# Opening a dense feed-forward by token halves instead of by whole transposed tiles

## The chip, the cores and the metric

The kernel runs on one core of a Trainium2 chip. The metric is the device time of one execution in microseconds (us). Three runs of the kernel before gave 2145.64, 2147.93 and 2148.13 us, median 2147.93 us.

## The reference, cut to what matters

The reference is two transformer blocks on 256 tokens of width 1024. The first has two layers of attention with a short convolution and a mixture of 32 experts. The second has four dense feed-forward networks (two per layer), with a pooling mixer in its first layer and a sparse attention in its second. The change touches the dense feed-forwards only:

```python
def rms_norm(x, g):
    xf = x.astype(jnp.float32)
    y = xf * lax.rsqrt(jnp.mean(xf * xf, axis=-1, keepdims=True) + EPS)
    return (y * g.astype(jnp.float32)).astype(x.dtype)

def swiglu(x, w_gate, w_up, w_down):
    return (jax.nn.silu(x @ w_gate) * (x @ w_up)) @ w_down

    f = swiglu(rms_norm(x, g[0]), ffn_w_gate[i, 0], ffn_w_up[i, 0], ffn_w_down[i, 0])
    x = x + 0.5 * rms_norm(f, g[1])
```

`w_gate` and `w_up` are 1024 by 2816, `w_down` is 2816 by 1024, everything is float32.

## The kernel before, in words

The program is written out by hand for each engine, with semaphores between them; each engine does its instructions in the order in which they are written. The stages run one after the other: mix0, moe0, mix1, moe1, final, ffn00, pool, ffn01, ffn10, nsa, ffn11. The four stages whose names begin with ffn are the dense feed-forwards.

The two halves of the tokens, 128 each, are the tiles t = 0 and t = 1 of `x`. A stage may begin on a tile when the stage before has finished it (semaphore `x_ready`, once for each tile).

Float32 products are made of float32r pieces. A matrix W becomes a high part, W rounded to float32r, and a low part, W minus the high part; ACT makes the high part (function `high`, L1397), DVE the low part (function `low`, L1911). So does the input h: `hT_high` and `hT_low`. A product h W is then three sums: h high by W high, h high by W low, h low by W high. The float32r matmul holds 128 by 128 weights and streams token columns.

A feed-forward works through 11 blocks of 256 hidden columns. For each block PE forms the gate and up sums and multiplies the gated hidden values with `w_down` into PSUM. Block 0 is the opening, in `first_sums`; the others are in `wide_sums` (L1124) and `down` (L1138). The opening in the kernel before goes like this:

- PE transposes `x`, eight 128 by 128 pieces for tile 0 when its `x_ready` comes, then eight for tile 1 (`transpose_x`, L761). The results of both tiles lie side by side in PSUM banks 4 to 7, and a bank is announced (`hT_psum`) only when tile 1's pieces are in it too.
- ACT squares tile 0 of `x` for the norm (L1639), then takes banks 4 and 6 with the norm's gain to `hT_high`, four activations of 256 columns (L1644). DVE takes banks 5 and 7 in the same way (L2310). Then ACT squares tile 1 (L1649), and DVE makes `hT_low`, eight operations of 256 columns (L2317).
- PE forms the gate sums: 32 matmuls with h high (16 by W high, 16 by W low) and 16 with h low, all of 256 columns (L1111). A small product spreads the norm's factor (L1152). Then it forms the up sums in the same way.

The norm's factor itself is applied to the sums later, so PE does not wait for it at the start.

Of the kernel before, what the change touches and what calls it, by code (L numbers as in the profile page):

```python
# [14 lines left out]
P = 128  # L15
SEQ, D = 256, 1024
TT = SEQ // P
# [111 lines left out]
def build(nc, a, out, stages):  # L129
    ctx = ExitStack()  # L130
    with ctx:
# [595 lines left out]
        def _(pe):  # L727
# [363 lines left out]
                nc.switch_bb(f"no_more{l}")  # L1091

            def ffn(name):
                def products():
                    return ((0, hT_high), (1, hT_high), (0, hT_low))

                def split_cols(b, kind, part):
                    return split[:, buffer_of(b, kind), part, :].rearrange("p (k n) -> p k n", k=KT)

                def first_sums(kind):  # L1100

                    pe.wait_ge(S.w_low, w.to(S.w_low))
                    for n_, (part, hx) in enumerate(products()):
                        if kind == "gate" and n_ == 2:
                            pe.wait_ge(S.hT_low, w.to(S.hT_low))
                        for k in range(KT):
                            if kind == "gate" and n_ == 0 and k % 2 == 0:
                                odd = (k // 2) % 2
                                pe.wait_ge(S.hT_odd if odd else S.hT_even, w.to(S.hT_odd if odd else S.hT_even))
                            for ft in range(2):  # L1110
                                last = pe.matmul(PS[:, 2 * (kind == "up") + ft, 0:SEQ],  # L1111
                                                 split_cols(0, kind, part)[:, k, ft * P:(ft + 1) * P], hx[:, k, :],
                                                 start=(n_ == 0 and k == 0), stop=(n_ == 2 and k == KT - 1))
                    last.then_inc(S.ffn_used, 1)

                def wide_sums(b, kind):

                    bank = 4 + 2 * (b % 2) + (kind == "up")
                    pe.wait_ge(S.w_low, w.to(S.w_low))
                    for ft in range(2):  # L1120
                        n_ = 0
                        for part, hx in products():
                            for k in range(KT):
                                last = pe.matmul(PS[:, bank, ft * SEQ:(ft + 1) * SEQ],  # L1124
                                                 split_cols(b, kind, part)[:, k, ft * P:(ft + 1) * P],
                                                 hx[:, k, :], start=(n_ == 0), stop=(n_ == 3 * KT - 1))
                                n_ += 1
                    last.then_inc(S.ffn_used, 1)

                def down(b):  # L1130
                    pe.wait_ge(S.w_low, w.to(S.w_low))
                    pe.wait_ge(S.ffn_h, w.to(S.ffn_h))
                    for t in range(TT):
                        for c in range(2):
                            for ft in range(2):
                                for hpart, part in ((0, 0), (0, 1), (1, 0)):
                                    wv = split[:, buffer_of(b, "down"), part, :].rearrange("p (k n) -> p k n", k=2)
                                    last = pe.matmul(PS[:, 2 * t + c, :], ffn_hid[:, b % 2, hpart, ft, t * P:(t + 1) * P],  # L1138
                                                     wv[:, ft, c * 512:(c + 1) * 512],
                                                     start=(b == 0 and ft == hpart == part == 0),  # L1140
                                                     stop=(b == BLOCKS - 1 and ft == hpart == 1),
                                                     skip_group_check=True)
                            if b == BLOCKS - 1:
                                last.then_inc(S.f_done, 1)
                    if b < BLOCKS - 1:
                        last.then_inc(S.ffn_used, 1)

                transpose_x(name, 4)
                first_sums("gate")
                pe.wait_ge(S.diag_made, w.to(S.diag_made))  # L1150
                for t in range(TT):
                    last = pe.matmul(PS[:, 4, t * P:(t + 1) * P], ones, FB.sF[:, t, 0:P], start=True, stop=True)  # L1152
                last.then_inc(S.r_wide, 1)
                first_sums("up")
                wide_sums(1, "gate")
                wide_sums(1, "up")
                down(0)
                with pe.Fori(0, 2) as p:
                    w.enter(p, {S.w_low: 12, S.ffn_h: 4})
                    for b in range(1, 5):  # L1160
                        wide_sums(b + 1, "gate")
                        wide_sums(b + 1, "up")
                        down(b)
                    w.leave(2)
                wide_sums(10, "gate")
                wide_sums(10, "up")
                down(9)
                down(10)
                w.past(S.w_high, 3 * BLOCKS)
                for k in range(LOADS["ffn"]):  # L1170
                    w.past(S.loaded[n[0] % RING], 16)
                    n[0] += 1
# [218 lines left out]
        def _(act):  # L1391
# [244 lines left out]
            def ffn(name, following):  # L1636
                gain = FFN_GAIN[name]
                x_now()
                act.activation(FB.junk, x[:, 0, :], ACT.Square, accum_out=ss[:, 0:1]).then_inc(S.act_step, 1)  # L1639
                act.wait_ge(S.act_step, w.to(S.act_step))  # L1640
                for b in (0, 2):
                    act.wait_ge(S.hT_psum, w.to(S.hT_psum))
                    for k in range(2):
                        i = act.activation(hT_high[:, 2 * b + k, :], PS[:, 4 + b, k * SEQ:(k + 1) * SEQ], ACT.Copy,  # L1644
                                           scale=gT[:, gain, 2 * b + k:2 * b + k + 1])
                    i.then_inc(S.hT_even, 1)
                    w.past(S.hT_psum)
                x_now()
                act.activation(FB.junk, x[:, 1, :], ACT.Square, accum_out=ss[:, 1:2]).then_inc(S.act_step, 1)  # L1649
                act.wait_ge(S.act_step, w.to(S.act_step))  # L1650
                roots(root, ss, D, S.root_ready)

                def silu(b):
                    act.wait_ge(S.ffn_gated, w.to(S.ffn_gated))
                    flat = FB.sF.rearrange("p a b -> p (a b)")
                    act.activation(flat, flat, ACT.Silu).then_inc(S.ffn_silu, 1)

                def follow(b):

                    act.wait_ge(S.ffn_used, w.to(S.ffn_used))  # L1660
                    high(name, b + 1, "gate" if b else "up")
                    silu(b)
                    act.wait_ge(S.ffn_used, w.to(S.ffn_used))
                    if b:
                        high(name, b + 1, "up")
                        act.wait_ge(S.ffn_used, w.to(S.ffn_used))
                    high(name, b, "down")

                high(name, 1, "gate")
                follow(0)  # L1670
                per = {S.ffn_used: 12, S.ffn_gated: 4}
                per.update({S.loaded[r]: 16 for r in range(RING)})
                with act.Fori(0, 2) as p:
                    w.enter(p, per)
                    for b in range(1, 5):
                        follow(b)
                    w.leave(2)
                follow(9)
                act.wait_ge(S.ffn_used, w.to(S.ffn_used))
                high(name, 10, "down")  # L1680
                silu(10)
                table_for_roots()
                counted[0] = first_slot(name) + LOADS["ffn"]
                act.wait_ge(S.ffn_used, w.to(S.ffn_used, 2))
                if following[:3] == "ffn":
                    first_high(following)
                post(lambda t: r_square[:, t:t + 1])
# [150 lines left out]
        def _(v):  # L1838
# [465 lines left out]

            def ffn(name, following):
                gain = FFN_GAIN[name]
                for b in (1, 3):
                    v.wait_ge(S.hT_psum, w.to(S.hT_psum, 2))
                    for k in range(2):
                        i = v.tensor_scalar(hT_high[:, 2 * b + k, :], PS[:, 4 + b, k * SEQ:(k + 1) * SEQ],  # L2310
                                            gT[:, gain, 2 * b + k:2 * b + k + 1], None, ALU.mult)
                    i.then_inc(S.hT_odd, 1)
                w.past(S.hT_odd, 2)
# [276 lines left out]
```

## Time and profile before

| | |
|---|---|
| median of 3 runs | 2147.93 us |
| the profiled execution | 2145.97 us |
| its span (first to last instruction) | 2144.1 us |
| PE busy | 2062.1 us, 96% of the span |
| DVE, ACT busy | 848.9 us, 677.4 us |
| mean granted clock of PE | 0.983 of 2.4 GHz |
| chain that ended last, by engine | PE 82%, DMA 12%, DVE 4%, ACT 1% |
| first float32r sums of the four openings (L1111) | start 1146.5 to 1959.8 us |

The median stands 1.96 us above the profiled execution. A timeline row gives start, duration, engine, line, operation, output and inputs, and how many instructions are merged; the brackets at its end hold the idle time before it and who ended it. A clock of 0.5 is 1.2 GHz, one of 1.00 is 2.4 GHz.

### The profile page before, as it was taken

To read this page: it belongs to the slowest core of one execution; us is meant where nothing else is said; L and a number is where in the kernel's file an instruction comes from. 1 tells how busy PE (TensorE), PEld (TensorE's weight loads), DVE (VectorE), ACT (ScalarE), POOL (GpSimd) and SP (SyncE) were. 2 spreads that over 40 slices of the span, in tenths; PEclk is the share of its full clock that TensorE was granted. 3 is DMA by queue.
4 is the path that set the end of the run, shared out by engine and by line. 5 is a ranking of instruction groups with operands and counts; after the bars stand their busy time and mean duration, and the time that the engine had idled before them with its cause. 6 is when DMAs were issued, how large, how long until landed. Compare 5 with 4: busy or idle time off the path is not lost.

```text
span 2144.1 us, 29006 instructions
## 1 busy us (share of the span) xinstructions
PE 2062.1 (96%) x12249; PEld 1429.7 (67%) x12249; DVE 848.9 (40%) x1225; ACT 677.4 (32%) x956; POOL 16.2 (1%) x29
## 2 busy tenths in 40 slices
PE   8999999999999999999998999899999999999998
PEld 7854444444497444444447998799989974657997
DVE  6831111111475111111116555555475541465554
ACT  5421111111352111111115333433353331463333
POOL 2000000000000000000000000000000000000000
PEclk9999999999999999999999999899999999899999
DMA  8589999999748999999998625444555344404620
GB/s 272 237 377 428 429 428 428 429 427 429 298 158 357 425 428 428 427 430 428 428 424 318 233 100 202 181 161 154 187 195 198 138 169 155 159 1 158 236 98 20
DMA packets 117391, 599.08 MB, mean 279 GB/s; under 512 B 6259, under 2 KB 21835, under 8 KB 92732
## 3 DMA queue, kind: packets, MB, share of 16 engines
q1 hardware_dynamic: 115170, 592.01, 68.7%
q0 software_dynamic: 1888, 5.78, 1.0%
q8 instruction: 64, 1.05, 0.2%
q14 instruction: 19, 0.16, 0.0%
q10 hardware_dynamic: 250, 0.08, 0.0%
HBM read 596.80 MB, written 1.05 MB: 279 GB/s over the span
## 4 chain that ended last, share of the span: by engine, by line
PE 82%; DMA 12%; DVE 4%; ACT 1%; issue 1%; SPq 0%; DVEq 0%; ACTq 0%
PE PS L1124 21%; PE PS L971 16%; PE PS L1138 11%; PE PS L984 8%; DMA ring<-in_w_expert_up 6%; DMA work<-in_w_expert_up 4%; PE PS L958 4%; PE PS L1212 3%; PE PS L817 3%; PE PS L1111 2%; PE PS L994 2%; PE PS L869 2%; PE PS L1365 1%; DMA ring<-in_ffn_w_up 1%; DVE x L1887 1%; PE PS L1011 1%
## 5 line engine op out<-in xcount | busy, mean ns | idle before, releaser
L1397 ACT ACTIVATE split<-ring 128x2048 fp32r<-128x2048 f32 x132 | 253.3, 1921 | 424.9 <-PE PS L1124 268.5
L1911 DVE TENSOR_TENSOR split<-ring,split 128x2048 fp32r<-128x2048 f32 x132 | 302.4, 2293 | 178.6 <-ACT split L1397 173.3
L1124 PE MATMUL PS<-hT_high,split 128*128 128x256 f32 x2560 | 329.1, 281 | 0.0
L1124 PEld LDWEIGHTS PS<-hT_high,split 128*128 128x128 f32 x2560 | 316.5, 189 | 2.8
L971 PE MATMUL PS<-ring,xs 128*64 128x512 f32 x1344 | 301.8, 604 | 16.4 <-DMA ring<-in_w_expert_up 16.4
L1138 PE MATMUL PS<-split,ffn_hid 128*128 128x512 f32 x1056 | 246.9, 390 | 0.0
L971 PEld LDWEIGHTS PS<-ring,xs 128*64 128x64 f32 x1344 | 99.3, 139 | 213.0 <-issue 201.5
L984 PE MATMUL PS<-ring,work 128*64 128x512 f32 x672 | 226.6, 595 | 0.0
L1138 PEld LDWEIGHTS PS<-split,ffn_hid 128*128 128x128 f32 x1056 | 195.5, 188 | 39.0
L2175 DVE TENSOR_TENSOR work<-PS,work 128x512 f32<-128x512 f32 x32 | 22.1, 692 | 396.3 <-PE PS L971 396.3
L1124 PE MATMUL PS<-hT_low,split 128*128 128x256 f32 x1280 | 178.3, 282 | 0.0
L2181 DVE SCALAR_TENSOR_TENSOR y_low<-PS,work,y_high 128x512 fp32r<-128x512 f32 x64 | 48.0, 751 | 307.1 <-ACT y_high L1598 307.1
L1124 PEld LDWEIGHTS PS<-hT_low,split 128*128 128x128 f32 x1280 | 163.6, 189 | 0.0
L971 PE MATMUL PS<-work,xs 128*64 128x512 f32 x704 | 155.1, 593 | 4.8 <-DMA work<-in_w_expert_up 4.8
L984 PE MATMUL PS<-work 128*64 128x512 f32 x352 | 155.7, 595 | 0.0
L1397 ACT ACTIVATE work<-PS 128x512 f32<-128x512 f32 (+1 forms) x65 | 40.0, 618 | 299.6 <-PE PS L1011 283.9
L984 PEld LDWEIGHTS PS<-ring,work 128*64 128x64 f32 x672 | 68.5, 137 | 82.4 <-issue 80.0
L971 PEld LDWEIGHTS PS<-work,xs 128*64 128x64 f32 x704 | 52.6, 137 | 104.6 <-issue 104.6
L958 PE MATMUL PS<-work,hp 128*128 128x128 f32 x1024 | 119.7, 275 | 0.4 <-DVE work L2154 0.4
L958 PEld LDWEIGHTS PS<-work,hp 128*128 128x128 f32 x1024 | 116.8, 192 | 1.3 <-issue 1.3
L1598 ACT ACTIVATE y_high<-PS,work 128x512 fp32r<-128x512 f32 x64 | 44.0, 687 | 186.2 <-PE PS L984 186.2
L984 PEld LDWEIGHTS PS<-work 128*64 128x64 f32 x352 | 46.4, 137 | 49.0 <-issue 47.8
(309 smaller groups left out, 2002.6 us busy)
## 6 DMA issues: line engine op xcount, KB each, us to landing
ring<-in_w_expert_gate SPq DMA_DIRECT2D x44, 2048.0 KB, 26.0
ring<-in_w_expert_down SPq DMA_DIRECT2D x42, 2048.0 KB, 29.2
ring<-in_w_expert_up SPq DMA_DIRECT2D x40, 2048.0 KB, 25.8
work<-in_w_expert_up SPq DMA_DIRECT2D x24, 2048.0 KB, 25.8
work<-in_w_expert_down SPq DMA_DIRECT2D x22, 2048.0 KB, 26.9
work<-in_w_expert_gate SPq DMA_DIRECT2D x20, 2048.0 KB, 26.4
ring<-in_ffn_w_gate SPq DMA_DIRECT2D x20, 2048.0 KB, 8.3
ring<-in_ffn_w_up SPq DMA_DIRECT2D x20, 2048.0 KB, 8.7
```

The costliest lines, as they stand in the source:

```text
L817: last = pe.matmul(PS[:, bank, (c % 2) * SEQ:(c % 2 + 1) * SEQ], wv[:, k, c * P:(c + 1) * P], hx[:, k, :], start=(n_ == 0 and k == 0), sto ...
L869: last = pe.matmul(PS[:, bank + h, :], src[:, c, t * P:(t + 1) * P], wv[:, c, h * 512:(h + 1) * 512], start=(n_ == 0 and c == 0), stop=(n_ ...
L958: last = pe.matmul(PS[:, 6 + b, (k % 4) * P:(k % 4 + 1) * P], hp[:, t, k * P:(k + 1) * P], EB.OH[:, t, :], start=(t == 0), stop=(t == 1))
L971: last = pe.matmul(PS[e * CAP:(e + 1) * CAP, bank, :], xs[:, k, e * CAP:(e + 1) * CAP], slot_of(slots[e], KT)[:, k, :], start=(k == 0), st ...
L984: last = pe.matmul(PS[e * CAP:(e + 1) * CAP, 6 + c, :], EB.hT[:, k, e * CAP:(e + 1) * CAP], slot_of(slots[e], 4)[:, k, c * 512:(c + 1) * 512],
L1124: last = pe.matmul(PS[:, bank, ft * SEQ:(ft + 1) * SEQ], split_cols(b, kind, part)[:, k, ft * P:(ft + 1) * P], hx[:, k, :], start=(n_ == 0 ...
L1138: last = pe.matmul(PS[:, 2 * t + c, :], ffn_hid[:, b % 2, hpart, ft, t * P:(t + 1) * P], wv[:, ft, c * 512:(c + 1) * 512], start=(b == 0 a ...
L1212: last = pe.matmul(PS[:, banks[t], offs[t]:offs[t] + width], hT[:, k, t * P:(t + 1) * P], wv[:, k, :], start=(k == 0), stop=(k == KT - 1))
L1397: return act.activation(o, i, ACT.Copy)
L1598: act.activation(y_high[:, c, :], PS[:, 6 + c, :], ACT.Copy, scale=EB.gs[:, 0:1]).then_inc(s.y_high, 1)
L1911: v.tensor_tensor(at[:, 1], src, at[:, 0], ALU.subtract).then_inc(S.w_low, 1)
L2181: v.scalar_tensor_tensor(y_low[:, c, :], PS[:, 6 + c, :], EB.gs[:, 0:1], y_high[:, c, :], ALU.mult, ALU.subtract).then_inc(s.y_made, 1)
```

## The change

PE's opening is rewritten for all four feed-forwards. `turn(t)` transposes one tile and announces each bank as soon as that tile is in it. The gate sums with h high are made for tile 0 alone (128 columns) and then for tile 1 alone. The sums with h low, for gate and up, come last. ACT takes the four banks of tile 0 by itself, before it squares tile 0; the second tile is shared by ACT and DVE as before, 128 columns at a time. In the diff, `w` counts what each engine has waited for, and `w.past` steps over a count.

```diff
--- before.py
+++ after.py
@@ -1091,27 +1091,62 @@
                 nc.switch_bb(f"no_more{l}")
 
             def ffn(name):
+                made = stages.index(name) - 1
+
                 def products():
                     return ((0, hT_high), (1, hT_high), (0, hT_low))
 
                 def split_cols(b, kind, part):
                     return split[:, buffer_of(b, kind), part, :].rearrange("p (k n) -> p k n", k=KT)
 
-                def first_sums(kind):
-
+                def turn(t):
+
+                    pe.wait_ge(S.x_ready, TT * made + t + 1)
+                    for k in range(KT):
+                        last = pe.transpose(PS[:, 4 + k // 2, (k % 2) * SEQ + t * P:(k % 2) * SEQ + (t + 1) * P],
+                                            x[:, t, k * P:(k + 1) * P], ident)
+                        if k % 2:
+                            last.then_inc(S.hT_psum, 1)
+
+                def sums(kind, part, hx, tokens=slice(0, SEQ), first=False, last_part=False, arrived=None):
+
+                    for k in range(KT):
+                        if arrived is not None and k % 2 == 0:
+                            arrived(k)
+                        for ft in range(2):
+                            last = pe.matmul(PS[:, 2 * (kind == "up") + ft, tokens],
+                                             split_cols(0, kind, part)[:, k, ft * P:(ft + 1) * P], hx[:, k, tokens],
+                                             start=(first and k == 0), stop=(last_part and k == KT - 1), skip_group_check=True)
+                    return last
+
+                def first_tile_taken(k):
+                    pe.wait_ge(S.act_took, w.to(S.act_took))
+
+                def second_tile_taken(k):
+                    odd = (k // 2) % 2
+                    pe.wait_ge(S.hT_odd if odd else S.hT_even, w.to(S.hT_odd if odd else S.hT_even))
+
+                def open_sums():
+
+                    one, two = slice(0, P), slice(P, SEQ)
+                    turn(0)
+                    pe.wait_ge(S.w_high, w.to(S.w_high))
+                    sums("gate", 0, hT_high, one, first=True, arrived=first_tile_taken)
+                    turn(1)
                     pe.wait_ge(S.w_low, w.to(S.w_low))
-                    for n_, (part, hx) in enumerate(products()):
-                        if kind == "gate" and n_ == 2:
-                            pe.wait_ge(S.hT_low, w.to(S.hT_low))
-                        for k in range(KT):
-                            if kind == "gate" and n_ == 0 and k % 2 == 0:
-                                odd = (k // 2) % 2
-                                pe.wait_ge(S.hT_odd if odd else S.hT_even, w.to(S.hT_odd if odd else S.hT_even))
-                            for ft in range(2):
-                                last = pe.matmul(PS[:, 2 * (kind == "up") + ft, 0:SEQ],
-                                                 split_cols(0, kind, part)[:, k, ft * P:(ft + 1) * P], hx[:, k, :],
-                                                 start=(n_ == 0 and k == 0), stop=(n_ == 2 and k == KT - 1))
-                    last.then_inc(S.ffn_used, 1)
+                    sums("gate", 1, hT_high, one)
+                    sums("gate", 0, hT_high, two, arrived=second_tile_taken)
+                    sums("gate", 1, hT_high, two)
+                    pe.wait_ge(S.w_low, w.to(S.w_low))
+                    sums("up", 0, hT_high, first=True)
+                    sums("up", 1, hT_high)
+                    pe.wait_ge(S.hT_low, w.to(S.hT_low))
+                    sums("gate", 0, hT_low, last_part=True).then_inc(S.ffn_used, 1)
+                    pe.wait_ge(S.diag_made, w.to(S.diag_made))
+                    for t in range(TT):
+                        last = pe.matmul(PS[:, 4, t * P:(t + 1) * P], ones, FB.sF[:, t, 0:P], start=True, stop=True)
+                    last.then_inc(S.r_wide, 1)
+                    sums("up", 0, hT_low, last_part=True).then_inc(S.ffn_used, 1)
 
                 def wide_sums(b, kind):
 
@@ -1145,13 +1180,7 @@
                     if b < BLOCKS - 1:
                         last.then_inc(S.ffn_used, 1)
 
-                transpose_x(name, 4)
-                first_sums("gate")
-                pe.wait_ge(S.diag_made, w.to(S.diag_made))
-                for t in range(TT):
-                    last = pe.matmul(PS[:, 4, t * P:(t + 1) * P], ones, FB.sF[:, t, 0:P], start=True, stop=True)
-                last.then_inc(S.r_wide, 1)
-                first_sums("up")
+                open_sums()
                 wide_sums(1, "gate")
                 wide_sums(1, "up")
                 down(0)
@@ -1166,7 +1195,7 @@
                 wide_sums(10, "up")
                 down(9)
                 down(10)
-                w.past(S.w_high, 3 * BLOCKS)
+                w.past(S.w_high, 3 * BLOCKS - 1)
                 for k in range(LOADS["ffn"]):
                     w.past(S.loaded[n[0] % RING], 16)
                     n[0] += 1
@@ -1636,12 +1665,18 @@
             def ffn(name, following):
                 gain = FFN_GAIN[name]
                 x_now()
+                for b in range(4):
+                    act.wait_ge(S.hT_psum, w.to(S.hT_psum))
+                    for k in range(2):
+                        i = act.activation(hT_high[:, 2 * b + k, 0:P], PS[:, 4 + b, k * SEQ:k * SEQ + P], ACT.Copy,
+                                           scale=gT[:, gain, 2 * b + k:2 * b + k + 1])
+                    i.then_inc(S.act_took, 1)
                 act.activation(FB.junk, x[:, 0, :], ACT.Square, accum_out=ss[:, 0:1]).then_inc(S.act_step, 1)
                 act.wait_ge(S.act_step, w.to(S.act_step))
                 for b in (0, 2):
                     act.wait_ge(S.hT_psum, w.to(S.hT_psum))
                     for k in range(2):
-                        i = act.activation(hT_high[:, 2 * b + k, :], PS[:, 4 + b, k * SEQ:(k + 1) * SEQ], ACT.Copy,
+                        i = act.activation(hT_high[:, 2 * b + k, P:SEQ], PS[:, 4 + b, k * SEQ + P:(k + 1) * SEQ], ACT.Copy,
                                            scale=gT[:, gain, 2 * b + k:2 * b + k + 1])
                     i.then_inc(S.hT_even, 1)
                     w.past(S.hT_psum)
@@ -2304,10 +2339,12 @@
 
             def ffn(name, following):
                 gain = FFN_GAIN[name]
+                w.past(S.hT_psum, 4)
+                w.past(S.act_took, 4)
                 for b in (1, 3):
                     v.wait_ge(S.hT_psum, w.to(S.hT_psum, 2))
                     for k in range(2):
-                        i = v.tensor_scalar(hT_high[:, 2 * b + k, :], PS[:, 4 + b, k * SEQ:(k + 1) * SEQ],
+                        i = v.tensor_scalar(hT_high[:, 2 * b + k, P:SEQ], PS[:, 4 + b, k * SEQ + P:(k + 1) * SEQ],
                                             gT[:, gain, 2 * b + k:2 * b + k + 1], None, ALU.mult)
                     i.then_inc(S.hT_odd, 1)
                 w.past(S.hT_odd, 2)
```

PE's instructions from the end of moe1 on, in the opening of ffn00 (the other three openings are the same). First those of the kernel before:

```order
L761 MATMUL PS<-cst,x 128x128 x16
L1111 MATMUL PS<-hT_high,split 128x256 x32
L1111 MATMUL PS<-hT_low,split 128x256 x16
L1152 MATMUL PS<-work,cst 128x128 x2
L1111 MATMUL PS<-hT_high,split 128x256 x32
L1111 MATMUL PS<-hT_low,split 128x256 x16
L1124 MATMUL PS<-hT_high,split 128x256 x16
```

And those of the changed kernel at the same place (L1106 is the transpose in `turn`, L1117 the matmul in `sums`, L1147 the small product, L1159 `wide_sums`):

```order
L1106 MATMUL PS<-cst,x 128x128 x8
L1117 MATMUL PS<-hT_high,split 128x128 x16
L1106 MATMUL PS<-cst,x 128x128 x8
L1117 MATMUL PS<-hT_high,split 128x128 x48
L1117 MATMUL PS<-hT_high,split 128x256 x32
L1117 MATMUL PS<-hT_low,split 128x256 x16
L1147 MATMUL PS<-work,cst 128x128 x2
L1117 MATMUL PS<-hT_low,split 128x256 x16
L1159 MATMUL PS<-hT_high,split 128x256 x16
```

The 32 matmuls of 256 columns with which gate began have become 64 of 128 columns, 16 of them ahead of the second tile's transposes; gate's 16 sums with h low have moved behind the 32 of up.

ACT at the same place, in the kernel before:

```order
L1639 ACTIVATE work,small<-x 128x1024 [waits x_ready]
L1644 ACTIVATE hT_high<-PS,params 128x256 [waits hT_psum,act_step]
L1644 ACTIVATE hT_high<-PS,params 128x256
L1644 ACTIVATE hT_high<-PS,params 128x256 [waits hT_psum]
L1644 ACTIVATE hT_high<-PS,params 128x256
L1649 ACTIVATE work,small<-x 128x1024 [waits x_ready]
```

And in the changed kernel, from the third bank of the first tile on (L1671 takes the first tile, L1674 squares it, L1679 takes the second):

```order
L1671 ACTIVATE hT_high<-PS,params 128x128 [waits hT_psum]
L1671 ACTIVATE hT_high<-PS,params 128x128
L1671 ACTIVATE hT_high<-PS,params 128x128 [waits hT_psum]
L1671 ACTIVATE hT_high<-PS,params 128x128
L1674 ACTIVATE work,small<-x 128x1024
L1679 ACTIVATE hT_high<-PS,params 128x128 [waits hT_psum,act_step]
L1679 ACTIVATE hT_high<-PS,params 128x128
L1679 ACTIVATE hT_high<-PS,params 128x128 [waits hT_psum]
L1679 ACTIVATE hT_high<-PS,params 128x128
L1684 ACTIVATE work,small<-x 128x1024 [waits x_ready]
```

Eight takes of 128 columns stand ahead of the first squaring, and the four of the second tile have half the columns they had.

## Rows read from the trace of the kernel before

**Rows 1.** The page's first part: busy us, share of the span, instructions.

```profile
PE 2062.1 (96%) x12249; PEld 1429.7 (67%) x12249; DVE 848.9 (40%) x1225; ACT 677.4 (32%) x956; POOL 16.2 (1%) x29
```

**Rows 2.** Timeline, opening of ffn01: PE's transposes and first sums.

```profile
1367.00 1.97 PE L761 MATMUL PS<-cst,x 128*128 128x128 f32 x8 [4.17 <-DVE x L1887]
1369.78 1.97 PE L761 MATMUL PS<-cst,x 128*128 128x128 f32 x8 [0.81 <-DVE x L1887]
1371.55 5.17 PE L1111 MATMUL PS<-hT_high,split 128*128 128x256 f32 x32
```

**Rows 3.** Chain that ended last, ffn01: start us, us, what.

```profile
1369.78 1.97 PE PS L761 x8
1371.75 6.89 PE PS L1111 x48
1378.64 0.44 PE PS L1152 x4
1379.09 5.69 PE PS L1111 x48
```

**Rows 4.** Timeline, the other openings: PE's transposes in ffn00, ffn10, ffn11.

```profile
1143.02 3.68 PE L761 MATMUL PS<-cst,x 128*128 128x128 f32 x16 [7.05 <-DVE x L2554]
...
1562.70 1.97 PE L761 MATMUL PS<-cst,x 128*128 128x128 f32 x8 [4.01 <-DVE x L1887]
1565.67 1.97 PE L761 MATMUL PS<-cst,x 128*128 128x128 f32 x8 [1.00 <-DVE x L1887]
...
1944.30 1.04 PE L761 MATMUL PS<-cst,x 128*128 128x128 f32 x8
1947.55 1.97 PE L761 MATMUL PS<-cst,x 128*128 128x128 f32 x8 [2.21 <-DVE x L1887]
```

**Rows 5.** Chain that ended last: the first piece after the openings of ffn00, ffn10, ffn11.

```profile
1160.00 5.09 PE PS L1124 x43
...
1580.18 1.90 PE PS L1124 x16
...
1962.12 1.90 PE PS L1124 x16
```

**Rows 6.** Stretches: us, busy by engine, then PE's granted clock, DMA share, GB/s.

```profile
1148.50:1149.00 0.50, 0.50 (x5) 0.50 (x5) 0.50 (x2) 0.50 (x2) 0.00 (x0) 0.67 1.07 401
1374.00:1374.50 0.50, 0.50 (x6) 0.50 (x5) 0.50 (x2) 0.50 (x1) 0.00 (x0) 0.89 0.98 393
1568.50:1569.00 0.50, 0.50 (x5) 0.50 (x5) 0.46 (x3) 0.50 (x2) 0.00 (x0) 0.83 0.31 115
1947.50:1948.00 0.50, 0.45 (x2) 0.45 (x3) 0.00 (x0) 0.00 (x0) 0.00 (x0) 0.55 1.04 406
1950.50:1951.00 0.50, 0.50 (x5) 0.50 (x4) 0.50 (x2) 0.50 (x2) 0.00 (x0) 0.54 1.06 393
```

**Rows 7.** Narrow matmuls and weight loads (ns min/median/max): L1065 (moe router), L1111, L761.

```profile
109.23 3.65 PE L1065 MATMUL PS<-wr,hT 128*128 128x36 f32 x32
...
L1065 PEld LDWEIGHTS PS<-wr,hT x64: 188/192/192, 109.0 to 676.2; 128*128 128x128 f32 x64
L1065 PE MATMUL PS<-wr,hT x64: 193/279/279, 109.2 to 676.2; 128*128 128x36 f32 x64
...
L1111 PEld LDWEIGHTS PS<-hT_high,split x256: 187/188/338, 1146.5 to 1959.8; 128*128 128x128 f32 x128
...
L761 PEld LDWEIGHTS PS<-cst,x x8: 139/140/142, 1943.9 to 1945.0; 128*128 128x128 f32 x8
```

**Rows 8.** Groups by form: a plain float32 matmul of 128 columns.

```profile
L958 PE MATMUL PS<-work,hp 128*128 128x128 f32 x1024 | 119.7, 275 | 0.4 <-DVE work L2154 0.4
```

**Rows 9.** ACT and DVE: a PSUM take of 128 columns, ffn11's squaring, ffn01's h low.

```profile
L1551 ACT ACTIVATE oT_high<-PS,params 128x128 fp32r<-128x128 f32 x16 | 5.1, 385 | 0.0
...
1945.49 1.04 ACT L1639 ACTIVATE work<-x 128x1024 f32<-128x1024 f32 x1
...
1372.70 3.23 DVE L2317 SCALAR_TENSOR_TENSOR hT_low<-PS,params,hT_high 128x256 fp32r<-128x256 f32 x8
```

## The prediction

> **What bounds the kernel now.** I read the page's first part, then the chain that ended last around the four openings, then PE's timeline and granted clock there. PE is busy through nearly the whole span [rows 1], and once a feed-forward has begun, the chain runs on PE alone [rows 3]: whatever the opening takes longer or shorter, the end moves by it. The reader should see two things at the start of an opening. First, PE transposes tile 0 and then waits for tile 1: in ffn01 the second transposes begin 2.78 us after the first, with 0.81 us idle [rows 2]; in ffn10 it is 2.97 us and in ffn11 3.25 us, while in ffn00 all 16 transposes run in one piece [rows 4]. That gap is what the change can use. Second, PE's clock is at 1.2 GHz when an opening begins, because PE sat idle before, and rises to 2.4 GHz while the first sums run. From the stretches in which it changes [rows 6] (a mean of 0.67 means that 0.34 of the stretch was fast) the rises come at 1148.83, 1374.11, 1568.67 and 1950.96. Counted from where PE began to work without a gap [rows 2, 4] that is 5.8, 4.3, 3.0 and 3.4 us, mean 4.1. In ffn11 the first transposes still ran fast and the clock fell at 1947.55, after 2.21 us of idle.
>
> **The old path, as a check.** At full clock a transpose costs 0.11 us (eight in 1.04 us [rows 4], of which 0.27 is the length of the last one), a 256-column sum 5.69/48 = 0.1185, the small product 0.44 [rows 3]. From the second transposes on: 8 x 0.11 + 96 x 0.1185 + 0.44 = 12.70 us. A slow stretch does half the work, so half its length is added. ffn01: 12.70 + 4.3/2 = 14.85, against 15.00 in the chain [rows 3]. ffn10 gives 14.20 against 14.51, ffn11 14.40 against 14.57 [rows 4, 5]. The sum falls short by 0.2 us on average, which I add below.
>
> **What the change adds: 32 matmuls.** The 32 gate sums of 256 columns become 64 of 128 columns. This is the term that decides. Streaming half as many columns takes half the time, but each matmul loads its own 128 by 128 weights, and these loads double in number. No float32r matmul in the trace has fewer than 256 columns, so the price is bounded by neighbours.
>
> - Nearest: the router's matmuls stream only 36 columns over 128 by 128 weights, and still follow each other at (3.65 - 0.28)/31 = 0.109 us, 0.28 being the length of the last [rows 7]. Columns cannot be what they wait for. Their weight loads last 188 to 192 ns; the float32r loads of these sums last 187 to 188 ns, the same; the loads of transposes only 139 [rows 7]. So I take the float32r loads to be as slow as the router's: 0.109 us for a 128-column sum.
> - Below: if only columns counted. A 256-column sum spends 0.107 of its 0.1185 us on columns at 2.4 GHz; 0.053 + 0.012 = 0.065 us.
> - Just above: no cheaper than the 256-column sum, 0.1185 us.
> - Far above: as dear as a plain float32 matmul of 128 columns. Those take 119.7/1024 = 0.117 us a record [rows 8], and a float32 matmul leaves two records (the small product's two instructions leave four [rows 3]): 0.234 us.
>
> At 0.109 the halves cost 64 x 0.109 = 6.98 us where 32 x 0.1185 = 3.79 stood: 3.19 us more in each opening. Halving the columns saves almost nothing.
>
> The Trainium skill, "TensorE: Matmul & The Clock Gate", section "Back-to-back issue gap", gives about 81 ns for each 128-column matmul in a stream of weight loads and matmuls. By that figure 64 x 0.081 = 5.18 us would stand in each opening, 1.80 less, and the whole change would come to about -0.9 us instead of +6.3. The router row speaks against it; no run here shows the operation itself.
>
> **What it moves.** Tile 0's transposes and its 16 first sums now lie in the gap in which PE waited for tile 1. But PE takes its instructions in order, so tile 1's transposes stand behind those 16 sums. At 1.2 GHz these take 16 x 0.218 = 3.5 us and start some 1.7 us after the first transposes: they end 5.2 us in, or some 4 us in if the clock has risen meanwhile; tile 1 was ready after 2.8 to 3.3 us. The gap is filled, and overfilled.
>
> ACT's eight takes come at 5.1/16 = 0.32 us each [rows 9], 0.64 for a pair; four slow sums take 0.87, so PE does not wait for ACT while slow (at full clock four take 0.44, and it waits a little). ACT's squaring and tile 1's takes lie beside the 16 sums with W low that follow the second transposes: no cost, unless they need over 2.6 us from the start of those transposes.
>
> Moving h low to the end costs and saves nothing: in ffn01 DVE had it ready at 1372.70 + 3.23 = 1375.93 [rows 9], before the 32 sums ended at 1371.55 + 5.17 [rows 2], so there was no wait to remove; in its new place it has 4 us more. The up sums now end 2.4 us after gate's instead of 6.1, which brings ACT's and DVE's work on block 1 together; block 1's gate sums, 48 x 0.1185 = 5.7 us, cover that. If the cover were gone, `wide_sums` of block 1's up would wait. SP's and POOL's queues keep their order.
>
> **The sum.** At full clock the new opening is 16 x 0.11 + 64 x 0.109 + 64 x 0.1185 + 0.44 = 16.76 us from the first transposes, plus 0.2, plus half the slow stretch. PE now works without a gap from the first transposes, so I take the mean of the rows, 4.1 us: 16.76 + 0.2 + 2.05 = 19.0 us.
>
> - ffn00: 16.98 before (1143.02 to 1160.00) [rows 4, 5]: +2.0.
> - ffn01: 17.78 before (1367.00 to 1379.09 + 5.69 = 1384.78) [rows 2, 3]: +1.2.
> - ffn10: 17.48 before (1562.70 to 1580.18) [rows 4, 5]: +1.5.
> - ffn11: PE's first tile is long there, but ACT is at the end of nsa's work until 1945.49 [rows 9]. Eight takes and four last sums later it is 1948.5; then 8 x 0.11 + 48 x 0.109 + 64 x 0.1185 + 0.44 + 0.2 = 14.3 us, 1962.8, against 1962.12 [rows 5]. That is +0.7 if the sums keep the clock up, +2.4 if it falls as before for 3.4 us; in between, +1.6.
>
> Together +6.3 us. The profiled execution took 2145.97 us, 1.96 below the median; +6.3 is 2152.3 on the one and 2154.2 on the other. I forecast 2153 us.
>
> **The rivals.**
>
> 1. *The columns set the price*, not the weight loads. At 0.065 us each opening is 64 x 0.044 = 2.8 us shorter than in my sum: 6.3 - 11.2 = -4.9 us, 2142 us, faster. For it: weight loads overlap matmuls in every row here, and transposes load in 139 ns. Against: the router's 0.109. It decides from 0.109 - 6.3/256 = 0.084 us downward; the page's 81 ns lies just there and would give 2146 us. Chance 0.14 for both.
> 2. *Float32r below 256 columns runs as float32.* At 0.234 us: 64 x 0.125 x 4 = 32 us more, 2185 us. For it: every float32r matmul in this trace has at least 256 columns, so no row excludes it. Against: in the router's row the time does not follow the width either way, and no row shows a type losing its speed by its width. Chance 0.12.
> 3. *The clock rises sooner or later than I took.* At 3.0 us everywhere the sum falls by some 2 us, at 5.8 it grows by 3.4. This is a spread in my forecast, not another case.
> 4. *The change does not use the gap*, should ACT start on tile 0 late. Only in ffn11 is ACT busy; it is in the sum.
>
> **How the numbers follow.** My case has 0.74. Its own range, over clock and price (up to 0.1185 us, +2.4 in all), is 2149 to 2160. Adding the first rival, the range is 2141 to 2160; outside are the second rival and little else. A measurement tells 0.2%, 4.3 us, from no change. Of my case some three quarters lie above that (0.55), with rival 2 that makes slower 0.66 in all; same 0.25, from the low end of my case and the page's figure; faster 0.09, from rival 1.
>
> **What would show it.** In the profile after: starts of the 128-column sums 0.11 us apart at full clock, 0.22 at half; the second transposes 4 to 5.2 us after the first in ffn00, ffn01 and ffn10; openings of about 19 us from the first transposes to block 1's first sum; no wait on h low, and none on ACT beyond some tenths. Spacing of 0.065 or 0.23 us would make rival 1 or 2 right. The forecast also fails if the clock rises within 2 us, or does not fall at all.

## The result and the profile after

The changed kernel takes 2162.29 us (median of 4 runs, 2160.61 to 2162.51), the kernel before 2146.98 beside it (4 runs, 2145.64 to 2148.13): a ratio of 1.0070, 95% interval 1.0056 to 1.0085. It is slower, as forecast, but by some 15 us where 6.3 were forecast, and 2 us above the range. The profiled execution took 2162.24 us (span 2160.4), 16.3 more than the profiled one of before.

The first part of the page, as [rows 1]: PE has 128 matmuls more, 32 an opening; ACT has 32 instructions more, 8 an opening.

```profile
PE 2081.4 (96%) x12377; PEld 1449.5 (67%) x12377; DVE 847.0 (39%) x1225; ACT 683.4 (32%) x988; POOL 16.3 (1%) x29
```

PE's share of the span is 96% in both and tells nothing. The chain that ended last does. First ffn00 of the changed kernel, then ffn01 (start us, us, what); L1106 are the transposes, L1117 the opening's sums, L1147 the small product, L1159 the sums of block 1. The second answers to [rows 3].

```profile
1142.91 1.97 PE PS L1106 x8
1144.88 3.31 PE PS L1117 x16
1148.19 1.73 PE PS L1106 x8
1149.92 17.08 PE PS L1117 x96
1167.00 0.44 PE PS L1147 x4
1167.44 1.91 PE PS L1117 x16
1169.35 2.72 PE PS L1159 x23
```

```profile
1376.86 1.97 PE PS L1106 x8
1378.83 3.31 PE PS L1117 x16
1382.13 1.73 PE PS L1106 x8
1383.86 11.41 PE PS L1117 x96
1395.27 0.44 PE PS L1147 x4
1395.71 1.91 PE PS L1117 x16
1397.63 2.49 PE PS L1159 x21
```

Both openings issue the same instructions in the same order, and PE never waits in either. Yet the 96 sums behind the second transposes take 17.08 us in the one and 11.41 in the other. The granted clock is the difference. Stretches of the changed kernel, columns as in [rows 6]; the last number but two is the granted clock (1.00 is 2.4 GHz, 0.50 is 1.2 GHz):

```profile
1155.00:1155.50 0.50, 0.50 (x4) 0.50 (x4) 0.50 (x1) 0.00 (x0) 0.00 (x0) 0.50 1.05 418
...
1162.50:1163.00 0.50, 0.50 (x6) 0.50 (x5) 0.00 (x0) 0.00 (x0) 0.00 (x0) 0.88 1.07 401
1384.00:1384.50 0.50, 0.50 (x4) 0.50 (x3) 0.50 (x2) 0.50 (x2) 0.00 (x0) 0.52 0.94 385
...
1575.50:1576.00 0.50, 0.45 (x3) 0.45 (x3) 0.47 (x1) 0.00 (x0) 0.00 (x0) 0.63 1.07 426
...
1579.00:1579.50 0.50, 0.50 (x6) 0.50 (x6) 0.00 (x0) 0.50 (x2) 0.28 (x1) 0.96 0.00 0
...
1969.00:1969.50 0.50, 0.50 (x7) 0.50 (x6) 0.46 (x4) 0.00 (x0) 0.00 (x0) 1.00 1.16 442
```

In ffn00 the clock rises at 1162.62, 19.7 us after the first transposes; in ffn01 at 1384.48, 7.6 us after. In ffn10 it still fell just behind the first transposes' start, at 1575.63, and rose at 1579.04, 3.4 us later. In ffn11 it never falls. For ffn00 the timeline shows what PE did before the rise (start us, us, what; L1117 mixes 48 sums of 128 columns and then 32 of 256 in its group of 80; the last line is from a view that starts later and shows where those of 256 begin):

```profile
1142.91 1.97 PE L1106 MATMUL PS<-cst,x 128*128 128x128 f32 x8 [7.15 <-DVE x L2591]
1144.53 3.66 PE L1117 MATMUL PS<-hT_high,split 128*128 128x128 f32 x16
1147.99 1.93 PE L1106 MATMUL PS<-cst,x 128*128 128x128 f32 x8
1149.57 15.53 PE L1117 MATMUL PS<-hT_high,split 128*128 128x128 f32 x80
...
1159.85 2.87 PE L1117 MATMUL PS<-hT_high,split 128*128 128x256 f32 x12
```

A 128-column sum here costs (3.66 - 0.41)/15 = 0.217 us, 0.41 being the length of the last. 48 of them from 1149.57 take 10.4 us, and up's first sum of 256 columns begins at 1159.85. So for 10.3 us PE ran nothing but sums of 128 columns, busy throughout, at 1.2 GHz; the clock rose 2.8 us after the wider ones had begun.

Openings compared (from the first transposes to block 1's first sum, by the timelines, us; "rest" is the span without the four):

| kernel | ffn00 | ffn01 | ffn10 | ffn11 | sum | rest |
|---|---|---|---|---|---|---|
| before | 16.82 | 17.62 | 17.32 | 17.66 | 69.42 | 2074.68 |
| changed | 26.28 | 20.60 | 18.64 | 18.20 | 83.72 | 2076.68 |
| difference | +9.46 | +2.98 | +1.32 | +0.54 | +14.30 | +2.00 |

The 16.3 us of the two profiled executions are 14.3 in the openings and 2.0 elsewhere. The rest lies between 2072 and 2084 us in the profiled executions below, none of which was meant to touch it, so 2.0 is no finding.

### The profile page after: what moved, and what is told of

Same layout as the page of the kernel before. It is cut to its first block, busy times and chain, and to the rows that moved or that the text cites. A ratio compares the mean times of both kernels' runs of the same rounds, so it can differ in the third digit from the quotient of the medians.

```text
span 2160.4 us, 29298 instructions
## 1 busy us (share of the span) xinstructions
PE 2081.4 (96%) x12377; PEld 1449.5 (67%) x12377; DVE 847.0 (39%) x1225; ACT 683.4 (32%) x988; POOL 16.3 (1%) x29
## 4 chain that ended last, share of the span: by engine, by line
PE 83%; DMA 11%; DVE 4%; ACT 1%; issue 0%; DVEq 0%; ACTq 0%; SPq 0%
PE PS L1159 21%; PE PS L971 16%; PE PS L1173 10%; PE PS L984 8%; DMA ring<-in_w_expert_up 6%; DMA work<-in_w_expert_up 4%; PE PS L958 4%; PE PS L1241 3%; PE PS L1117 3%; PE PS L817 3%; PE PS L994 2%; PE PS L869 2%; PE PS L1394 1%; DMA ring<-in_ffn_w_up 1%; PE PS L1011 1%; PE PS L1317 1%
## 5 line engine op out<-in xcount | busy, mean ns | idle before, releaser
L1159 PE MATMUL PS<-hT_high,split 128*128 128x256 f32 x2560 | 329.1, 281 | 0.0
L1159 PEld LDWEIGHTS PS<-hT_high,split 128*128 128x128 f32 x2560 | 316.5, 189 | 2.8
L1159 PE MATMUL PS<-hT_low,split 128*128 128x256 f32 x1280 | 178.3, 282 | 0.0
L1159 PEld LDWEIGHTS PS<-hT_low,split 128*128 128x128 f32 x1280 | 163.6, 189 | 0.0
```

Of the source, the lines that this page charges most:

```text
L1159: last = pe.matmul(PS[:, bank, ft * SEQ:(ft + 1) * SEQ], split_cols(b, kind, part)[:, k, ft * P:(ft + 1) * P], hx[:, k, :], start=(n_ == 0 ...
```

## The experiments

Two questions were open: what each part of the change costs at a steady clock, and why the clock rose so late in ffn00. The theories: **A**, a narrow sum costs the load of its weights, and while PE runs nothing else the clock does not rise; **B**, putting h's low part last costs something; **C**, narrow sums count for the clock like other work, and ffn00 only fell on an unlucky moment. Sums of 128 columns or fewer are called narrow, those of 256 wide. The edits are shown shortened and their comments added; `...` stands for what is left out, W for the weights, and DH is 64. Openings are given as in the table above. The runs of the kernel before on the same chip gave 2146.53 (15 runs) beside e1 to e4, 2146.84 (29) beside e5 to e8 and 2150.93 (one) beside e9 and e10.

### e1: the order alone

The kernel before, all sums 256 columns wide, with the new order:

```diff
-first_sums("gate")                # W high x h high, W low x h high, W high x h low
+for kind in ("gate", "up"):
+    pe.wait_ge(S.w_low, w.to(S.w_low))
+    first_sums(kind, (0, 1))
+pe.wait_ge(S.hT_low, w.to(S.hT_low))
+first_sums("gate", (2,)).then_inc(S.ffn_used, 1)
...
-first_sums("up")
+first_sums("up", (2,)).then_inc(S.ffn_used, 1)
```

> Theory A (narrow sums: each 128-column sum costs its weight load, 0.11 us at 2.4 GHz and 0.22 at 1.2, and while only such sums run the clock does not rise): this kernel has no narrow sums, only gate's h-low sums moved behind up's high sums, so nothing changes: 2146 to 2149 us, openings of 17 to 18 us as before. Theory B (the order is what costs: h low last, up's sums bunched): a good part of the 15 us shows here, 2152 us or more.

Measured: 2145.24 us, ratio 0.9998 (0.9987 to 1.0010); openings 16.71, 17.68, 17.26, 17.69, 69.34 in all against 69.42. B falls. The timeline of its ffn01 (L1110 the opening's sums): 64 wide sums run in one piece, and no wait stands before the low part.

```profile
1370.21 1.97 PE L761 MATMUL PS<-cst,x 128*128 128x128 f32 x8 [0.82 <-DVE x L1890]
1371.98 9.03 PE L1110 MATMUL PS<-hT_high,split 128*128 128x256 f32 x64
1380.85 2.07 PE L1110 MATMUL PS<-hT_low,split 128*128 128x256 f32 x16
```

### e3: halves where the clock is already fast

The kernel before, with up's high sums (not gate's) split by token halves; they come late enough that the clock has risen:

```diff
+for t in range(TT):
+    for part in range(2):
+        for k in range(KT):
+            for ft in range(2):
+                pe.matmul(PS[:, 2 + ft, t * P:(t + 1) * P], ...,
+                          hT_high[:, k, t * P:(t + 1) * P], ...)
```

> The kernel before, with up's 32 high sums split into 64 of 128 columns; up begins when the clock is already at 2.4 GHz. Theory A: 0.109 to 0.111 us each, 3.2 us more in each of four openings, no other change: +13 us, 2160 us, and the clock stays at 2.4 GHz. If columns set the price (0.065 us): +1.5 us, 2148.5 us. If narrow sums let the clock fall again from 2.4 GHz: over +20 us.

Measured: 2162.23 us, ratio 1.0068 (1.0042 to 1.0094); openings 20.19, 20.99, 20.69, 21.04, 82.91 in all, 3.4 more in each. Its ffn00, timeline and then a stretch in it:

```profile
1159.98 7.34 PE L1107 MATMUL PS<-hT_high,split 128*128 128x128 f32 x64
```

```profile
1163.00:1163.50 0.50, 0.50 (x7) 0.50 (x6) 0.50 (x1) 0.49 (x2) 0.00 (x0) 1.00 1.03 410
```

With 0.28 for the last, (7.34 - 0.28)/63 = 0.112 us for a 128-column sum at 2.4 GHz, where 0.109 was forecast. The clock stays up through all 64. Its 13.5 us stand for the price alone, without a gap to use.

### e10 and e9: smaller weights, fewer columns

Two kernels made from e3 separate weights from columns; their edits are shown against e3. e10 gives each matmul half the weight columns and keeps its 128 tokens; e9 keeps the weights and streams only 64 tokens.

```diff
-for ft in range(2): pe.matmul(PS[:, 2 + ft, tokens], W[:, k, ft * P:(ft + 1) * P], hT_high[:, k, tokens])
+for f in range(4):  pe.matmul(PS[0:DH, 2 + f // 2, tokens], W[:, k, f * DH:(f + 1) * DH], hT_high[:, k, tokens])
```

```diff
-for t in range(TT): ... PS[:, 2 + ft, t * P:(t + 1) * P],  hT_high[:, k, t * P:(t + 1) * P]
+for t in range(4):  ... PS[:, 2 + ft, t * 64:(t + 1) * 64], hT_high[:, k, t * 64:(t + 1) * 64]
```

> e3 with up's 64 narrow high sums cut along the weights: 128 sums of 128 columns with weights of 128 by 64, all written to the lower 64 partitions, so that the up sums of block 0 are not the reference's. Theory A (the price goes with the number of weight columns loaded): 0.06 to 0.07 us each, about 8 us for 128, near the 7.2 us of e3 for half as many. If each matmul has a fixed price of 0.11 us whatever it loads: 14 us.

> e3 with up's high sums cut once more: 128 sums of 64 columns in each opening, weights still 128 by 128. Theory A (the weight load sets the price): the sums follow each other at 0.11 us as in e3 although each streams half as much; 128 of them take 14.2 us where e3's 64 take 7.2. If columns set the price: 0.04 us each, 5 us.

Measured, e10: 2163.18 us (one run); 128 matmuls take 7.92 us in ffn01, (7.92 - 0.28)/127 = 0.060 us each, half of e3's price at the same streamed columns.

```profile
1385.24 7.92 PE L1107 MATMUL PS<-hT_high,split 128*64 128x128 f32 x128
```

The price is that of the weights loaded. The Trainium skill, "TensorE: Matmul & The Clock Gate", section "LDWEIGHTS (loading the stationary operand)", puts a weight load at its columns divided by 1.2, in ns: an estimate of 107 ns for 128 columns and 53 for 64. The sums here followed each other every 0.112 and 0.060 us at 2.4 GHz, which agrees to within some 13%; at 1.2 GHz it was 0.217, which the rule does not tell.

Measured, e9: 2227.44 us (one run). The 14.2 us for 128 sums that the load price gave missed by far. Its ffn00: the timeline up to 1158.50, the timeline of the whole, then stretches:

```profile
1152.85 5.86 PE L1107 MATMUL PS<-hT_high,split 128*128 128x64 f32 x51
...
1152.85 22.02 PE L1107 MATMUL PS<-hT_high,split 128*128 128x64 f32 x128
```

```profile
1152.50:1153.00 0.50, 0.50 (x8) 0.50 (x6) 0.50 (x1) 0.32 (x1) 0.00 (x0) 1.00 1.05 401
1158.50:1159.00 0.50, 0.50 (x6) 0.50 (x5) 0.00 (x0) 0.00 (x0) 0.00 (x0) 0.87 1.04 385
1165.00:1165.50 0.50, 0.50 (x4) 0.50 (x4) 0.00 (x0) 0.00 (x0) 0.00 (x0) 0.50 1.07 393
```

At 2.4 GHz a 64-column sum costs 0.112 us too: (5.86 - 0.28)/50, 0.28 being the length of the last. But at 1158.87, 6.0 us after they began, the clock fell, with PE busy through every stretch, and the rest ran at 1.2 GHz. In the other three openings it fell 5.0 to 5.9 us after they began. Sums of 64 columns read as fully busy in the records and still did not hold 2.4 GHz here.

### e5: nothing but narrow sums

e1 with all 192 sums of an opening by token halves:

```diff
+for t in range(TT):
     for n_, (part, hx) in enumerate(products()):
...
-                PS[:, ..., 0:SEQ],  hx[:, k, :]
+                PS[:, ..., t * P:(t + 1) * P],  hx[:, k, t * P:(t + 1) * P]
```

> Whole tiles and h low last as in e1, but all 96 sums of an opening are split into 192 of 128 columns; the opening begins at 1.2 GHz as before. Theory A (while only narrow sums run the clock does not rise): in every opening where it has not risen during the transposes and the first few sums, it stays at 1.2 GHz through all narrow sums, 192 x 0.218 = 42 us, and rises only in block 1's wide sums: up to 27 us more in such an opening, 2200 to 2255 us in all. Theory C (the rise depends on the moment, not on the width): a rise 3 to 7 us after PE begins, openings of about 26 us, 2180 us.

Measured: 2231.49 us (one run); openings 26.12, 46.40, 46.58, 26.67. Timeline of its ffn01, and stretches in it:

```profile
1385.66 27.54 PE L1111 MATMUL PS<-hT_high,split 128*128 128x128 f32 x128
1413.00 7.03 PE L1111 MATMUL PS<-hT_low,split 128*128 128x128 f32 x32
...
1420.64 7.07 PE L1111 MATMUL PS<-hT_low,split 128*128 128x128 f32 x32
1427.51 3.18 PE L1126 MATMUL PS<-hT_high,split 128*128 128x256 f32 x16
```

```profile
1400.00:1400.50 0.50, 0.50 (x4) 0.50 (x3) 0.00 (x0) 0.00 (x0) 0.00 (x0) 0.50 0.53 172
...
1429.50:1430.00 0.50, 0.50 (x5) 0.50 (x4) 0.36 (x2) 0.16 (x1) 0.00 (x0) 0.64 1.08 414
```

For 41.9 us, from 1385.66 to 1427.51, PE ran narrow sums (and four short products) without a gap at 1.2 GHz; the clock rose at 1429.86, 2.4 us after wide sums began. ffn10 shows the same: 41.9 us at 1.2 GHz from 1611.44 to 1653.29, and a rise 5.3 us after wide sums began. That is A, and C in its full form falls. In ffn00 of the same execution the clock had risen earlier, at 1149.97, and there all the narrow sums ran fast. Timeline, then stretches:

```profile
1147.12 3.34 PE L761 MATMUL PS<-cst,x 128*128 128x128 f32 x16 [6.92 <-DVE x L2560]
1150.60 0.63 PE L1111 MATMUL PS<-hT_high,split 128*128 128x128 f32 x4
```

```profile
1149.50:1150.00 0.50, 0.50 (x5) 0.50 (x4) 0.50 (x1) 0.38 (x2) 0.00 (x0) 0.53 1.07 406
...
1160.00:1160.50 0.50, 0.50 (x7) 0.50 (x6) 0.00 (x0) 0.00 (x0) 0.00 (x0) 1.00 1.03 410
```

So all these narrow sums, 192 in an opening, left the clock where they found it, at either level. What ran before that rise were transposes alone, after 6.92 us of idle; in the ffn00 of e9 and of e10 too the clock rose during the transposes, 3.4 and 3.2 us after the first. The Trainium skill, "TensorE: Matmul & The Clock Gate", section "Part 4: PE-mode transpose", says that the full clock doesn't engage for transposes in PE's transpose mode; these rows speak against it for the float32 transposes of this kernel, and the measurement decides.

### e4: the changed kernel with the clock kept up

Unused matmuls of 512 columns ahead of the opening (a helper that the kernel has, L1053) in three of the four, in time in which PE waits anyway:

```diff
+keep_clock({"ffn00": 28, "ffn01": 17, "ffn10": 16, "ffn11": 0}[name], 7)
 open_sums()
```

> The changed kernel with PE kept busy by idle-time matmuls (512 columns, result unused) ahead of the openings of ffn00, ffn01 and ffn10, so that they begin at 2.4 GHz. Theory A: once fast, the clock stays fast through narrow sums (as in ffn11); openings of 17.5 to 18.5 us from the first transposes, sum of the four about 72 us against 84 in the changed kernel and 70 before: 2147 to 2151 us. If the loss were in the price of the narrow sums alone and not in the clock, it would stay near 2160 us; if narrow sums also let a fast clock fall, ffn00's opening stays above 22 us.

Measured: 2153.44 us (6 runs, 2147.06 to 2156.95), ratio 1.0031 (1.0011 to 1.0051); openings 17.58, 17.57, 17.57, 18.20, 70.92 in all. Its ffn00:

```profile
1135.52 6.66 PE L1053 MATMUL PS<-ident_r 128*128 128x512 f32 x28
1142.66 1.09 PE L1106 MATMUL PS<-cst,x 128*128 128x128 f32 x8 [0.48 <-DVE x L2592]
1143.97 2.12 PE L1117 MATMUL PS<-hT_high,split 128*128 128x128 f32 x16 [0.22 <-ACT hT_high L1672]
...
1146.75 9.40 PE L1117 MATMUL PS<-hT_high,split 128*128 128x128 f32 x80
```

The same instructions, now at 2.4 GHz, take 83.72 - 70.92 = 12.80 us less. The median came out above the 2147 to 2151 that I expected, while the openings explain only +1.5; the profiled execution itself took 2147.06. Where the other runs lost the rest isn't settled.

### e2: wide sums earlier

The changed kernel's instructions with up's 32 wide sums moved ahead of 32 of gate's narrow ones, so that narrow work alone is shorter:

```diff
 turn(1)
 pe.wait_ge(S.w_low, w.to(S.w_low))
-sums("gate", 1, hT_high, one)
 sums("gate", 0, hT_high, two, arrived=second_tile_taken)
-sums("gate", 1, hT_high, two)
 sums("up", 0, hT_high, first=True)
 sums("up", 1, hT_high)
+sums("gate", 1, hT_high, one)
+sums("gate", 1, hT_high, two)
```

> Same instructions as the changed kernel; up's 32 sums of 256 columns stand ahead of 48 - 16 = 32 of the narrow gate sums instead of behind them. Theory A: in ffn00 the clock rises 2 to 6 us after the wide sums begin, some 6 us sooner than in the changed kernel; its opening falls from 26.4 to 22 to 24 us, the others move by under 1.5 us: 2156 to 2160 us. Theory C (the clock's rise in ffn00 was late by its moment in the run, whatever PE does): it rises as late as before, about 19 us after the first transposes, 2162 us.

Measured: 2159.19 us, ratio 1.0068 (1.0046 to 1.0091); openings 19.07, 20.90, 20.23, 18.67, 78.87 in all. It does not test what it was for: in ffn00 the clock rose at 1148.45, before a wide sum began. Timeline and stretch:

```profile
1144.97 1.97 PE L1106 MATMUL PS<-cst,x 128*128 128x128 f32 x8 [7.13 <-DVE x L2591]
1146.59 2.87 PE L1117 MATMUL PS<-hT_high,split 128*128 128x128 f32 x16
```

```profile
1148.00:1148.50 0.50, 0.50 (x4) 0.50 (x4) 0.50 (x1) 0.50 (x1) 0.00 (x0) 0.55 1.04 406
```

Up to here the instructions are those of the changed kernel, where the rise did not come. So C is right in one half: how soon the rise comes behind the same transposes depends on the moment at which they fall, and the changed kernel's ffn00 missed it. A holds for what follows: once both turns of transposes had missed it, as in the changed kernel's ffn00, only wide sums brought it. The rise did come while narrow sums ran, in e2 at 1148.45, 1380.6 and 1578.5, and in the changed kernel's ffn01 and ffn10, but each time 0.9 to 1.9 us after a turn of transposes had given way to them; further into the narrow sums of an opening no run shows one.

### e6, e7, e8: a better version?

If the clock is what an opening loses, keep it up in the kernel before (e6), in e1's order (e7), and with tile 0 taken early but whole sums (e8). Each has e4's matmuls ahead and, in tile 1's wait, a few more:

```diff
+keep_clock({"ffn00": 28, "ffn01": 17, "ffn10": 16, "ffn11": 0}[name], 7)
 (transposes of tile 0)
+keep_clock({"ffn00": 2, "ffn01": 7, "ffn10": 7, "ffn11": 9}[name], 0)
 (transposes of tile 1)
```

> The kernel before with unused 512-column matmuls in PE's idle time ahead of the openings of ffn00, ffn01 and ffn10 and between the two tiles' transposes in all four, so that the clock is at 2.4 GHz throughout. Theory A: each opening loses its slow share, 1.5 to 2.6 us, and may gain a wait on h low of some 0.7 us that the slow clock hid: 2147 - 5 to 8 = 2139 to 2142 us. Theory B or C say nothing of it. If these matmuls delay PE past the arrival of a tile, 2145 us.

> e1's order (h low last, wide sums) with e6's unused matmuls. If at 2.4 GHz the sums reach h low before DVE has made it, moving it last saves that wait, some 0.7 us an opening against e6: 2136 to 2140 us. If there is no such wait, the same as e6.

> As e7, and ACT takes tile 0's four banks by itself while PE waits for tile 1, as in the changed kernel, but all sums stay at 256 columns and wait for both tiles. After the second tile only half the columns are left to take, so the first sums start some 0.2 to 0.4 us sooner than in e7: 2135 to 2139 us. If a bank shared by both tiles makes the second transposes wait for ACT, it is slower than e7 by up to 1 us an opening.

Measured: e6 2143.80 us, ratio 0.9992 (0.9980 to 1.0004), openings 67.48; e7 2145.24, 0.9994 (0.9982 to 1.0005), openings 65.38; e8 2147.30, 1.0007 (0.9996 to 1.0018), openings 66.48. Keeping the clock up gains 1.9 us in the openings of the kernel before, not the 8.3 that half of its four slow stretches comes to: a faster PE comes to waits that the slow one hid, and tile 1 comes no sooner. e6's ffn00:

```profile
1152.06 0.72 PE L1111 MATMUL PS<-hT_high,split 128*128 128x256 f32 x4 [0.43 <-ACT hT_high L1653]
1153.65 3.58 PE L1111 MATMUL PS<-hT_high,split 128*128 128x256 f32 x28 [0.87 <-DVE hT_high L2319]
1157.69 2.18 PE L1111 MATMUL PS<-hT_low,split 128*128 128x256 f32 x16 [0.47 <-DVE hT_low L2326]
```

e7 removes the last of these: at a steady 2.4 GHz, and only there, h low last is worth 67.48 - 65.38 = 2.1 us. e8's early take still waits 0.50 to 1.35 us on ACT, by opening (0.69 in ffn01, where e7 waits 0.43), and its openings are 1.1 longer than e7's in all. None of the three can be told from the kernel before by its time, and none reached the 2135 to 2142 us expected of them, so no version that beats both is shown.

## Why the prediction was right and wrong

**Right: direction, path and price.** The sum said 16.76 + 0.2 us at full clock plus half the slow stretch. With the stretches that were granted it gives, against the chain:

| | slow stretch, us | 16.96 + half of it | chain |
|---|---|---|---|
| ffn00 | 19.7 | 26.8 | 26.44 |
| ffn01 | 7.6 | 20.8 | 20.77 |
| ffn10 | 3.4 | 18.7 | 18.80 |

The 128-column sum taken from the router at 0.109 us is 0.112 in e3, so rivals 1 and 2 are out. The Trainium skill's 81 ns ("TensorE: Matmul & The Clock Gate", section "Back-to-back issue gap") doesn't hold for these float32r sums: e3's 0.112 us decides.

**Right: what moved.** The second transposes start 5.08, 5.07 and 4.32 us after the first in ffn00, ffn01 and ffn10 (4 to 5.2 forecast). No wait on h low, and ACT makes PE wait only in ffn11, 0.90 us, more than the "some tenths" that I had named. There the clock stayed up, as in the case that I had put at +0.7: 0.54 by the timelines. Timeline of ffn11:

```profile
1961.97 2.12 PE L1117 MATMUL PS<-hT_high,split 128*128 128x128 f32 x16 [0.90 <-ACT hT_high L1671]
```

**Wrong: the length of the slow stretch.** The step that failed is "PE now works without a gap from the first transposes, so I take the mean of the rows, 4.1 us", and with it rival 3, "a spread in my forecast, not another case", which ended at 5.8. The rows it rests on [rows 6] were taken while PE ran transposes and then wide sums [rows 2]; the change puts narrow sums there, and those did not bring it in 41.9 us of e5. So the stretch became 19.7 us in ffn00, which makes the term (19.7 - 4.1)/2 = 7.8 us too small, and 7.6 in ffn01, where it ended just behind the second transposes, 1.75 too small. The openings came out 7.5 and 1.8 us over the forecast there, and 0.2 and 1.1 under it in ffn10 and ffn11: together the 8.0 us by which +14.3 exceeds +6.3. I had carried work without a gap over as the condition of the rise and had not asked what kind of work it was; as failures of the clock I named a rise within 2 us and no fall, not a late rise.

**Luck.** How far the forecast missed was in part chance. e2's ffn00 began with the same instructions, and its clock rose after 3.5 us; by the same sum that rise would take (19.7 - 3.5)/2 = 8.1 us off the changed kernel, an estimate of 2154 us, inside the range. The changed kernel's clock is known from the profiled execution alone, though its four runs lie within 2 us of each other. What the range lacked is the case in which the rise misses the transposes and then waits for wide sums.

One slip in the working changes nothing: 0.55 and 0.12 make 0.67, not 0.66.

**What the change costs at a steady clock.** e4 against e6 is 70.92 - 67.48 = +3.4 us, so of the +14.3 some 10.9 are clock: keeping it up gains 12.80 in the changed kernel (e4), 1.94 in the kernel before (e6). At full clock the gap and the new order pay back most of what the doubled loads cost: e3 pays 13.5 without either. The order alone is worth 2.1 (e7 against e6).

## What to carry to other kernels

When a change narrows matmuls, price them by the weights they load, not by the columns they stream, and look for the price in the narrowest matmul that the trace has. Then ask what runs while PE's clock is still down: put the widest matmuls there, and split where the clock is already up. (That this order helps is argued from e5; e2 was to test it, but its clock rose before a wide sum ran.) A busy share of 96% shows neither the loads nor the clock; read the granted clock of each short stretch beside it.

## What the runs showed of the hardware

- Long runs of 128-column float32r sums with 128 by 128 weights left the clock at the level they found: 41.9 us at 1.2 GHz in ffn01 and in ffn10 of e5, all of ffn00 at 2.4 GHz in the same execution. While such sums ran in an opening, a rise came only in the first 1.9 us behind transposes.
- 64-column sums did not even hold it: 2.4 GHz was lost 5.0 to 6.0 us after they began in all four openings of e9, with no idle time on PE.
- Wide sums brought the rise 2.4 us (ffn01 of e5), 2.8 (the changed kernel's ffn00) and 5.3 (ffn10 of e5) after they began.
- The price of a narrow sum goes with its weights' columns and with the clock: 0.112 us (128) and 0.060 (64) at 2.4 GHz, 0.217 (128) at 1.2 GHz.
- The same first instructions, after 7.13 and 7.15 us of idle, found the rise 3.5 us after the first transposes in e2's ffn00, and 19.7 us after them in the changed kernel's. What sets the moment stays open.
